# A one-column Silu on ScalarE ahead of the expert loop and at the head of each of its iterations

## The chip, the cores and the metric

One core of a Trainium2 chip (trn2) runs the whole kernel. The metric is the device time of one execution in microseconds. Five engines work side by side, each on its own queue of instructions: TensorE (PE), VectorE (DVE), ScalarE (ACT), GpSimd (POOL) and SyncE (SP), which here only issues transfers. They wait for each other through semaphores.

## The reference

The input is 256 frames of width 1024, with 16 learned tokens put ahead. Two layers follow. In each, a normed copy of the stream goes through one wide projection and three parallel mixers (attention with forget gates, a convolution module, causal pooling), which are gated, summed, projected and added. Then comes a feed-forward part: dense in the first layer, and in the second the one that this case is about, two of eight experts for each token:

```python
logits = hf @ w_router + b_router
top_v, top_i = lax.top_k(logits, 2)
gates = softmax(top_v)
combine = sum(one_hot(top_i, 8) * gates[..., None], axis=1)
for e in range(8):
    y = (silu(hf @ w_e_gate[e]) * (hf @ w_e_up[e])) @ w_e_down[e]
    out = out + combine[:, e:e + 1] * y
```

An expert has a gate and an up matrix of 1024 x 3584 and a down matrix of 3584 x 1024, in float32.

## The kernel before

**Blocks.** All weights stream from DRAM in blocks of 1 MB (128 partitions x 2048 numbers, `raw`). So that TensorE can multiply float32 with little loss, each block is split in two: ScalarE copies `raw` to the rounded `w_hi` (a Copy activation, line 1272 in the expert loop), and VectorE subtracts it from `raw` to give `w_lo` (line 1672). TensorE then multiplies `w_hi` with the high and the low part of the activations, and `w_lo` with the high part: 12 matmuls of 512 columns for each block (line 1008). There are seven `raw` buffers and three pairs `w_hi`/`w_lo`. A copy to `w_hi` therefore waits until TensorE has finished the block three before (`wait_split_used`).

**The expert loop.** The program sorts tokens into jobs of one expert and up to 128 tokens. The number of jobs is known only on the chip, so every engine reads it (`value_load`, on ScalarE line 1263) and runs a hardware loop (`Fori`) over the jobs. In this run there are nine. One job takes 42 blocks, in seven steps: step i has two gate blocks, two up blocks, and the two down blocks of step i-1. The first four blocks of an iteration (numbered from 0 here) are two of gate and two of up, the next two are gate blocks of step 1.

**Order on ScalarE.** ScalarE runs its instructions in the order of the program. Ahead of the loop it has split the first three blocks (`AHEAD = 3`, line 1256). In the body it copies block 3, then waits until both gate blocks are multiplied and applies Silu to the product in PSUM (line 1280, 128 x 512), copies further blocks, and so on through the steps; `act_hi` (line 1285) is the high part of the hidden activations. At the end of the body it copies the first three blocks of the next job (`high_parts(EB + AHEAD - 1)`), and then, once the last down block is multiplied, scales the two halves of the result out of PSUM into `ytok` (line 1294). Then the next iteration begins with the copy of its block 3.

**Other engines.** TensorE multiplies a block when VectorE has counted up `lo_ready`; nothing else holds it at the start of an iteration but `x_ready`. SyncE fetches a block into a `raw` buffer as soon as VectorE has used it (line 628). VectorE multiplies Silu's result with the up product (line 1735), and GpSimd scatters `ytok` to DRAM.

**Tables of ScalarE.** An activation function needs a table that holds it. The program names no tables: the toolchain puts an ACT_TABLE_LOAD where it finds one needed, and the profile shows it under the line of the activation behind it. Ahead of the expert loop the functions are Sqrt (line 1249), Exp (line 1251) and then Copies (lines 1256 to 1261); in the loop only Copy and Silu occur. Line 1130 already has a one-column activation of the same kind as the change adds, a Sqrt to `root_warm` ahead of each norm.

Of the kernel before, what the change touches and what calls it, by code (L numbers as in the profile page):

```python
# [8 lines left out]
ACT = mybir.ActivationFunctionType  # L9
# [6 lines left out]
P = 128  # L16
# [71 lines left out]
def trunk_program(nc, shapes, h0, constants, norm_ffn, w_in, w_attn_o, w_conv_o, w_pool_o, w_out, w_ff_gate, w_ff_up,  # L88
                  w_ff_down, w_e, xs_rows, f_rows, out):

    _, SEQ, D = shapes["x"]
    META = shapes["meta"][0]
    DEPTH, _, IN_W = w_in.shape
    HD = shapes["q_norm"][1]
    ATT_W = w_attn_o.shape[1]
# [122 lines left out]
    with ctx:  # L220
        def sb(name, shape, dt=F32):
            return ctx.enter_context(nc.sbuf_tensor(name, shape, dt))
# [12 lines left out]
        ones = sb("ones", [P, P])  # L235
# [30 lines left out]
        qgain = sb("qgain", [P, 2])  # L266
        eps = sb("eps", [P, 2])
        root_warm = sb("root_warm", [P, 1])
        nmax = sb("nmax", [P, 2, 3])
        rsum = sb("rsum", [P, 2, 3])  # L270
        rinv = sb("rinv", [P, 2, 3])
# [220 lines left out]
        def block_parts(name):  # L492

            n = index[name]
            _, _, k, c = blocks[n]
            return [w[:, n % SPLIT, 0:k * c].rearrange("p (k n) -> p k n", k=k) for w in (w_hi, w_lo)]
# [78 lines left out]
        def wait_split_used(eng, job, b):  # L575


            eng.wait_ge(split_used, job * EB + (b + 1 + SPLIT))
# [519 lines left out]
        def _(act_e):  # L1098
            a_ = nc.scalar.activation
# [161 lines left out]
            a_(ytok[:, 0:1], ones[:, 0:1], ACT.Copy).then_inc(y_taken, 2)  # L1261
            act_e.wait_ge(routed, 3)
            jobs = act_e.value_load(n_jobs[0:1, 0:1], min_val=EXPERTS, max_val=MAX_JOBS)
            with act_e.Fori(0, jobs) as job:
                split = [AHEAD]

                def high_parts(upto):

                    for b in range(split[0], upto + 1):
                        act_e.wait_ge(landed[b % RAW], job * (16 * (EB // RAW)) + 16 * (b // RAW + 1))  # L1270
                        wait_split_used(act_e, job, b - SPLIT)
                        a_(w_hi[:, b % SPLIT, :], raw[:, b % RAW, :], ACT.Copy).then_inc(hi_ready, 1)  # L1272
                        split[0] = b + 1

                for i in range(FB + 1):
                    if i < FB:
                        end = epos["g", i, 1]
                        high_parts(end + 2)
                        wait_split_used(act_e, job, end)
                        a_(esilu[:, i % 2, :], psum[i % 2][:, :], ACT.Silu).then_inc(silu_done, 1)  # L1280
                    if i == FB:
                        high_parts(EB - 1)
                    if i > 0:
                        act_e.wait_ge(turn_done, job * FB + i)
                        a_(act_hi[:, (i - 1) % 2, :], psum[3][:, :], ACT.Copy).then_inc(turn_high, 1)
                for u in range(2):
                    act_e.wait_ge(x_turned, job * 2 + (u + 3))
                    a_(xg_hi[:, u * BANK:(u + 1) * BANK], psum[4 + u][:, :], ACT.Copy).then_inc(x_high, 1)
                high_parts(EB + AHEAD - 1)
                act_e.wait_ge(s_out, job * 16 + 16 * N_OUT)  # L1290
                act_e.wait_ge(slots_ready, job * 5 + 5)
                for half in range(2):
                    wait_split_used(act_e, job, EB - 1)
                    a_(ytok[:, half * BANK:(half + 1) * BANK], psum[6 + half][:, :], ACT.Copy, scale=gate_now[:, 0:1]).then_inc(y_taken, 1)  # L1294
# [487 lines left out]
```

## Time and profile before

| | |
|---|---|
| runs, us | 1868.81, 1872.03, 1872.62 (median 1872.03) |
| profiled execution | 1869.08 us, span 1867.3 us from its first instruction to its last |
| mean granted TensorE clock | 0.977 of full speed |
| TensorE matmul | 1782.4 us busy, 95% of the span |
| VectorE | 1411.1 us, 76% |
| ScalarE | 1148.6 us, 62% |
| largest group on VectorE | `w_lo` at line 1672, 381 of 2290 ns |
| largest group on ScalarE | `w_hi` at line 1272, 378 of 1919 ns |

The span is what one execution shows between the first and the last instruction; the 1.8 us between it and the execution's own time lie around it. Shares are averages over the whole span. The expert loop begins at about 743 us and takes the rest. Times in rows of a timeline are microseconds from the start of the span.

### The profile page before, as it was taken

The page shows a single profiled execution, that of the slowest core. Times are in us where ns is not written, and L with a number is a line of the kernel's source. Part 1 is how long each engine was busy: PE and PEld are TensorE (multiplying, and loading weights), DVE is VectorE, ACT ScalarE, POOL GpSimd, SP SyncE. Part 2 cuts the span into 40 slices and gives each one's busy share as a digit, 9 for nine tenths or more (in the row PEclk, how much of TensorE's full clock was granted, in tenths as well). Part 3 has the DMA queues.
Part 4 walks back from the last instruction along what each step waited for, and adds up shares of the span by engine and source line. Part 5 has one row for each costly group of instructions (what it writes and reads, how often), then busy time and mean ns, then how long its engine had stood idle before and what let it go on. Part 6 is the DMA issues. An engine that isn't in the chain of part 4 may idle for free.

```text
span 1867.3 us, 26245 instructions
## 1 busy us (share of the span) xinstructions
PE 1782.4 (95%) x9882; PEld 1529.7 (82%) x9882; DVE 1411.1 (76%) x1400; ACT 1148.6 (62%) x1002; POOL 336.5 (18%) x130
## 2 busy tenths in 40 slices
PE   7899989999889988999999999999999999999997
PEld 6788889999878878887887887878878778788785
DVE  7984553550698465888888888888888888888887
ACT  4344443443434443777777777777787777777775
POOL 0224216778022510010100100101001001010010
PEclk9999999999999998999999999999999999999998
DMA  6442334555444336999999999999999999999994
GB/s 218 150 136 91 129 121 158 170 169 183 134 151 135 113 113 259 367 362 355 373 372 355 372 354 370 376 354 365 372 360 373 353 369 371 358 366 368 363 376 176
DMA packets 144253, 514.12 MB, mean 275 GB/s; under 512 B 8208, under 2 KB 81984, under 8 KB 95424
## 3 DMA queue, kind: packets, MB, share of 16 engines
q1 hardware_dynamic: 140208, 498.80, 72.2%
q0 software_dynamic: 3984, 14.45, 2.8%
q8 instruction: 44, 0.72, 0.2%
q14 instruction: 17, 0.14, 0.0%
HBM read 505.34 MB, written 7.88 MB: 275 GB/s over the span
## 4 chain that ended last, share of the span: by engine, by line
PE 60%; ACT 4%; DVE 4%; issue 2%; DMA 0%; ACTq 0%; POOL 0%; POOLq 0%; DVEq 0%
PE bank L1008 52%; PE bank L761 4%; PE bank L1053 1%; ACT w_hi L1272 1%; DVE w_lo L1672 1%; DVE bank L1457 1%; ACT L1280 1%; ACT L1272 1%; ACT ytok L1294 0%; PE bank L1063 0%; ACT w_hi L1107 0%; DVE w_lo L1326 0%; DVE gates L1554 0%; PE bank L1026 0%; DMA out_y<-ytok,slot_now 0%
## 5 line engine op out<-in xcount | busy, mean ns | idle before, releaser
L1672 DVE TENSOR_TENSOR w_lo<-raw,w_hi 128x2048 fp32r<-128x2048 f32 x381 | 869.8, 2290 | 145.6 <-ACT w_hi L1272 143.9
L1272 ACT ACTIVATE w_hi<-raw 128x2048 fp32r<-128x2048 f32 x378 | 724.4, 1919 | 226.4 <-PE bank L1008 226.3
L1008 PE MATMUL bank<-w_hi,xg_hi 128*128 128x512 f32 x1008 | 404.5, 401 | 8.8 <-DVE w_lo L1672 7.7
L1008 PE MATMUL bank<-w_hi,xg_lo 128*128 128x512 f32 x1008 | 398.9, 396 | 0.0
L761 PE MATMUL bank<-hn_hi,w_hi 128*128 128x272 f32 (+1 forms) x1152 | 345.3, 300 | 20.2 <-DVE hn_lo L1350 8.6
L761 PE MATMUL bank<-hn_hi,w_lo 128*128 128x272 f32 (+1 forms) x1152 | 335.8, 291 | 0.0
L761 PE MATMUL bank<-hn_lo,w_hi 128*128 128x272 f32 (+1 forms) x1152 | 335.4, 291 | 0.0
L689 POOL TENSOR_TENSOR w_lo<-raw,w_hi 128x2048 fp32r<-128x2048 f32 (+1 forms) x53 | 241.4, 4570 | 250.4 <-ACT w_hi L1107 250.4
L1008 PE MATMUL bank<-w_lo,xg_hi 128*128 128x512 f32 x1008 | 276.0, 395 | 0.0
L761 PEld LDWEIGHTS bank<-hn_hi,w_hi 128*128 128x128 f32 x1152 | 222.2, 193 | 28.7 <-issue 18.9
L1008 PEld LDWEIGHTS bank<-w_hi,xg_hi 128*128 128x128 f32 x1008 | 189.4, 188 | 58.5 <-DVE w_lo L1672 14.7
L1107 ACT ACTIVATE w_hi<-raw 128x2048 fp32r<-128x2048 f32 (+1 forms) x92 | 173.2, 1887 | 91.5 <-PE bank L761 53.7
L1008 PEld LDWEIGHTS bank<-w_lo,xg_hi 128*128 128x128 f32 x1008 | 189.3, 188 | 45.8
L1008 PEld LDWEIGHTS bank<-w_hi,xg_lo 128*128 128x128 f32 x1008 | 189.6, 188 | 42.8
L761 PEld LDWEIGHTS bank<-hn_lo,w_hi 128*128 128x128 f32 x1152 | 223.4, 194 | 0.5
L761 PEld LDWEIGHTS bank<-hn_hi,w_lo 128*128 128x128 f32 x1152 | 222.7, 193 | 0.0
L727 POOL TENSOR_TENSOR held<-spare 128x1 f32<-128x1 f32 x18 | 26.9, 1493 | 1048.7 <-ACT ytok L1294 536.6
L1008 PE MATMUL bank<-w_hi,act_hi 128*128 128x512 f32 x504 | 200.6, 398 | 0.0
L1008 PE MATMUL bank<-w_hi,act_lo 128*128 128x512 f32 x504 | 199.3, 395 | 0.0
L1008 PE MATMUL bank<-w_lo,act_hi 128*128 128x512 f32 x504 | 158.7, 396 | 0.0
L1326 DVE TENSOR_TENSOR w_lo<-raw,w_hi 128x2048 fp32r<-128x2048 f32 x39 | 89.0, 2284 | 47.9 <-ACT w_hi L1107 47.9
L1008 PEld LDWEIGHTS bank<-w_lo,act_hi 128*128 128x128 f32 x504 | 94.7, 188 | 22.8
(267 smaller groups left out, 1802.0 us busy)
## 6 DMA issues: line engine op xcount, KB each, us to landing
raw<-in_w_e SPq DMA_DIRECT2D x381, 1024.0 KB, 7.1
raw<-in_w_in SPq DMA_DIRECT2D x42, 1024.0 KB, 5.1
raw<-in_w_ff_gate SPq DMA_DIRECT2D x11, 1024.0 KB, 5.3
raw<-in_w_ff_up SPq DMA_DIRECT2D x11, 1024.0 KB, 5.2
raw<-in_w_ff_down SPq DMA_DIRECT2D x10, 1024.0 KB, 5.0
raw<-in_w_out SPq DMA_DIRECT2D x8, 1024.0 KB, 4.8
raw<-in_w_attn_o SPq DMA_DIRECT2D x4, 1024.0 KB, 4.9
fbm<-f_rows POOLq DMA_DIRECT2D x2, 1088.0 KB, 6.7
```

Of the source, the lines that this page charges most:

```text
L689: pool.tensor_tensor(block_shape(w_lo, n % SPLIT, n), block_shape(raw, n % RING, n), block_shape(w_hi, n % SPLIT, n).bitcast(F32), ALU.sub ...
L727: pool.tensor_tensor(held[:, :], spare[:, 0:1], spare[:, 1:2], ALU.add).then_inc(held_step, 1)
L761: mm = nc.tensor.matmul(bank[:, t0:L], w_part[:, kt, c0:c0 + P], x, start=(kt == 0 and n == 0), stop=(kt == kts - 1 and n == 2))
L1008: mm = nc.tensor.matmul(bank[:, :], lhs, w[:, k, c:c + BANK], start=(first and n == 0), stop=(last and n == total - 1))
L1053: tr = nc.tensor.transpose(psum[3][:, f * P:(f + 1) * P], ehid[:, f * P:(f + 1) * P], ident[:, :])
L1107: a_(block_shape(w_hi, n % SPLIT, n), block_shape(raw, n % RING, n), ACT.Copy).then_inc(block_high, 1)
L1272: a_(w_hi[:, b % SPLIT, :], raw[:, b % RAW, :], ACT.Copy).then_inc(hi_ready, 1)
L1280: a_(esilu[:, i % 2, :], psum[i % 2][:, :], ACT.Silu).then_inc(silu_done, 1)
L1326: v.tensor_tensor(block_shape(w_lo, n % SPLIT, n), block_shape(raw, n % RING, n), block_shape(w_hi, n % SPLIT, n).bitcast(F32), ALU.subtra ...
L1457: steps.did(v.reciprocal(bank[:, 0:L], bank[:, 0:L]))
L1672: v.tensor_tensor(w_lo[:, b % SPLIT, :], raw[:, b % RAW, :], w_hi[:, b % SPLIT, :].bitcast(F32), ALU.subtract).then_inc(lo_ready, 1)
```

## The change

A tile of two columns is added, and two activations on ScalarE. One stands between the reading of the job count and the loop, one is the first instruction in the loop's body. Both apply Silu to a column of the constant `ones`; nobody reads what they write, and they neither wait for a semaphore nor raise one.

```diff
@@ -266,6 +266,7 @@
         qgain = sb("qgain", [P, 2])
         eps = sb("eps", [P, 2])
         root_warm = sb("root_warm", [P, 1])
+        silu_warm = sb("silu_warm", [P, 2])
         nmax = sb("nmax", [P, 2, 3])
@@ -1261,7 +1262,9 @@
             a_(ytok[:, 0:1], ones[:, 0:1], ACT.Copy).then_inc(y_taken, 2)
             act_e.wait_ge(routed, 3)
             jobs = act_e.value_load(n_jobs[0:1, 0:1], min_val=EXPERTS, max_val=MAX_JOBS)
+            a_(silu_warm[:, 0:1], ones[:, 0:1], ACT.Silu)
             with act_e.Fori(0, jobs) as job:
+                a_(silu_warm[:, 1:2], ones[:, 0:1], ACT.Silu)
                 split = [AHEAD]
 
                 def high_parts(upto):
```

## Rows read from the trace of the kernel before

**Rows 1.** The page: busy times of the engines, and clock and DMA in 40 slices.
```profile
PE 1782.4 (95%) x9882; PEld 1529.7 (82%) x9882; DVE 1411.1 (76%) x1400; ACT 1148.6 (62%) x1002; POOL 336.5 (18%) x130
...
PEclk9999999999999998999999999999999999999998
DMA  6442334555444336999999999999999999999994
```

**Rows 2.** Waits of TensorE in the loop, 743 to 1867 us: total us, times, longest.
```profile
PE bank L1008 <- DVE w_lo L1672: 7.7, 16, 0.6
```

**Rows 3.** Instructions of lines 1272 and 1280: durations in ns, first and last start.
```profile
L1272 ACT ACTIVATE w_hi<-raw x378: 1902/1920/1927, 746.5 to 1853.6; 128x2048 fp32r<-128x2048 f32 x189
L1272 ACT ACT_TABLE_LOAD  x9: 1283/1283/1283, 743.0 to 1733.2; - x9
...
L1280 ACT ACT_TABLE_LOAD  x9: 1283/1283/1283, 748.4 to 1736.5; - x9
```

**Rows 4.** Timeline of TensorE, first iteration: first matmul of blocks 1, 3 and 4.
```profile
746.30 0.39 PE L1008 MATMUL bank<-w_hi,xg_hi 128*128 128x512 f32 x1
...
751.90 0.39 PE L1008 MATMUL bank<-w_hi,xg_hi 128*128 128x512 f32 x1
...
754.70 0.40 PE L1008 MATMUL bank<-w_hi,xg_hi 128*128 128x512 f32 x1
```

**Rows 5.** Timeline of TensorE, second iteration: first matmul of blocks 0, 2, 3, 4, 5.
```profile
865.52 0.39 PE L1008 MATMUL bank<-w_hi,xg_hi 128*128 128x512 f32 x1
...
871.12 0.39 PE L1008 MATMUL bank<-w_hi,xg_hi 128*128 128x512 f32 x1
...
874.40 0.50 PE L1008 MATMUL bank<-w_hi,xg_hi 128*128 128x512 f32 x1 [0.32 <-DVE w_lo L1672]
...
878.11 0.49 PE L1008 MATMUL bank<-w_hi,xg_hi 128*128 128x512 f32 x1 [0.64 <-DVE w_lo L1672]
...
881.01 0.40 PE L1008 MATMUL bank<-w_hi,xg_hi 128*128 128x512 f32 x1
```

**Rows 6.** Timeline of ScalarE from the end of the first iteration into the second.
```profile
867.54 1.25 ACT L1294 ACTIVATE ytok<-bank,gate_now 128x512 f32<-128x512 f32 x2
868.81 1.28 ACT L1272 ACT_TABLE_LOAD   x1
870.10 1.92 ACT L1272 ACTIVATE w_hi<-raw 128x2048 fp32r<-128x2048 f32 x1
872.04 1.28 ACT L1280 ACT_TABLE_LOAD   x1
873.33 0.60 ACT L1280 ACTIVATE esilu<-bank 128x512 f32<-128x512 f32 x1
873.83 5.59 ACT L1272 ACTIVATE w_hi<-raw 128x2048 fp32r<-128x2048 f32 x3
```

**Rows 7.** Timeline of VectorE in the same stretch: blocks 3, and 4 with 5.
```profile
872.06 2.29 DVE L1672 TENSOR_TENSOR w_lo<-raw,w_hi 128x2048 fp32r<-128x2048 f32 x1 [2.09 <-ACT w_hi L1272]
875.77 4.50 DVE L1672 TENSOR_TENSOR w_lo<-raw,w_hi 128x2048 fp32r<-128x2048 f32 x2 [1.42 <-ACT w_hi L1272]
```

**Rows 8.** Timeline of ScalarE where it enters the loop.
```profile
742.43 0.19 ACT L1261 ACTIVATE ytok<-ones 128x1 f32<-128x1 f32 x1
743.02 1.28 ACT L1272 ACT_TABLE_LOAD   x1 [0.40 <-issue]
746.50 1.92 ACT L1272 ACTIVATE w_hi<-raw 128x2048 fp32r<-128x2048 f32 x1 [2.20 <-PE bank L1008]
```

**Rows 9.** Groups of ScalarE by line: table loads of Exp and Ln in the mixers.
```profile
L1154 ACT ACT_TABLE_LOAD x2 | 2.6, 1283 | 0.0
L1156 ACT ACT_TABLE_LOAD x2 | 2.6, 1283 | 0.0
```

**Rows 10.** Waits of the DMA queue, and time to landing of line 628's loads in the loop.
```profile
SPq L628 <- DVE w_lo L1672: 875.8, 373, 4.6
...
DMA to landing us min/median/max: 5.7/7.1/10.7
```

## The prediction

> **What bounds the kernel now.** I read the page first: TensorE is busy 95% of the span, its granted clock is near full in all slices, and ScalarE and VectorE are at 62% and 76% [rows 1]. So TensorE sets the time, and ScalarE work counts only where TensorE ends up waiting for it. Next the waits of TensorE inside the expert loop: one kind recurs, for the low part `w_lo` from VectorE (line 1672), 7.7 us in 16 stops [rows 2]. Then the table loads: nine at line 1272 (the first high-part copy of an iteration) and nine at line 1280 (the first Silu of an iteration), each 1283 ns [rows 3]. The second of those at line 1280 starts at 872.04 [rows 6] and the ninth at 1736.5 [rows 3]: 864.46 us for seven iterations, a period of 123.49. Sixteen stops in nine iterations are two at each of the eight passages from one iteration to the next. That is where the loads stand.
>
> How much TensorE really loses there is read from the starts of the weight blocks. The undisturbed pitch is 2.80 us: in the first iteration, where the three blocks split ahead of the loop give cover, blocks 1, 3 and 4 start at 746.30, 751.90 and 754.70, 5.60 for two and 2.80 for one [rows 4]. In the second iteration block 0 starts at 865.52 and block 2 at 871.12, on pitch. Block 3 is due at 873.92 and starts at 874.40 (0.48 late); block 4, due 2.80 after that at 877.20, starts at 878.11 (0.91 late); block 5, due at 880.91, starts at 881.01 (0.10 late, the cost of filling the pipe again) [rows 5]. Together 1.49 us per passage, more than the 0.96 that the idle marks show (0.32 and 0.64), because the ends of matmuls are modelled. For eight passages that is **11.9 us**, the most that any edit of these loads can give back.
>
> Who makes them late: ScalarE. It ends the two copies of `ytok` at 868.79 (867.54 and 1.25), loads a table from 868.81 to 870.09, copies block 3 from 870.10, loads again from 872.04 to 873.32, runs the Silu at 873.33, and copies block 4 at 873.83 [rows 6]. VectorE subtracts block 3 from 872.06 to 874.35 and starts block 4 at 875.77 [rows 7]; TensorE follows within 0.05 us of the ends. So block 3's start trails its copy's start by 4.30 us (870.10 to 874.40), block 4's by 4.28 us (873.83 to 878.11).
>
> **The change, part by part.**
>
> The Silu at the head of the body. It is one column wide and becomes the first activation of the loop's block. The load at line 1272 then fetches Silu's table instead of some other that merely holds Copy. Copies and Silus share a table: of the 378 copies at line 1272 nearly all run after a Silu, and only nine, the first of each iteration, have a load ahead of them [rows 3]. So the load at line 1280 has nothing left to fetch and goes: nine of 1.28 us off ScalarE, eight of them where it matters. The one-column activation costs 0.19 us by its nearest row, the one-column Copy at line 1261, and an activation overlaps the one before by 0.10 us (the Silu from 873.33 lasts 0.60, the next copy starts at 873.83) [rows 6, 8]. I take 0.10 us net; the bounds are 0, if it is wholly overlapped, and 0.19, if nothing of it does.
>
> Does the head's own load go too? That is the one real question. With a Silu ahead of the loop, both ways into the body come with Silu's table loaded. In the kernel before they disagree (Exp's ahead of the loop, Silu's at the end of a pass), so the rows can't tell a toolchain that forgets at a loop's edge from one that compares the edges. I take **forgets**: a load was placed for a Copy, though Copy runs after any load in these rows, and one that reasons across the edge might have seen that. Exp and Ln on neighbouring lines get a load each as well [rows 9]: the placing looks at one function at a time. That is short-sighted, and fits forgetting.
>
> The Trainium skill (ScalarE activation tables: per-element evaluation and per-set limits, section on table sets in the compiler and the runtime) says loads are placed per block, by the greedy longest run. Per block agrees with the load that each iteration has at its head. The longest run does not: by it the head's load would already have been Silu's, the load of line 1280 would not exist, and the edit would cost 8 x 0.10 = 0.8 us and give nothing. The trace has that load nine times, so this part is set aside and has no chance of its own.
>
> The timeline of a passage then, on the clock of [rows 5 to 7]: `ytok` ends at 868.79, load 868.81 to 870.09, warm Silu at 870.10, block 3's copy at 870.20. Block 3 on TensorE at 870.20 + 4.30 = 874.50, 0.58 late against 873.92. The real Silu follows the copy as before, now with no load: it starts 1.82 to 1.92 us after the copy, at about 872.05; block 1 ended near 871.12, so its bank is ready. Block 4's copy starts 0.50 later at 872.55 and ends at 874.47; VectorE ends block 3 at 874.45 and block 4 at about 876.75. Block 4 is due at 877.30 and refill (0.10) puts it at 877.40: not late for its data. Block 5's copy can follow at once and is never late. A passage loses 0.58 + 0.10 = 0.68 instead of 1.49: **0.81 us less, 6.5 us in eight**. What is late next is still block 3, held by the head's load behind `ytok`.
>
> The Silu ahead of the loop. It adds a load (1.28) and 0.2 us once, after the job count is read. Before, ScalarE loaded from 743.02 to 744.30 and then stood idle for 2.20 us until TensorE had left block 0's buffer, and copied block 3 at 746.50 [rows 8]. Added are 1.28 and twice 0.2: 1.7 us under a cover of 2.20. Cost nil; if the cover fell short by the whole 1.7, block 3, which was on pitch there [rows 4], would be late by less than that, once, under 0.1%.
>
> No step is moved, no semaphore and no DMA is added, and nobody waits for the new activations but ScalarE's own queue behind them. The two new columns shift addresses of later tiles and cost nothing that a row shows.
>
> **Sum.** The profiled execution took 1869.08 us (span 1867.3). Less 6.5: **1862.6 us**. The median of the runs, 1872.03, is 2.95 above the profiled one; on that footing the same sum gives 1865.5.
>
> **The rivals.**
>
> A, no load is left in the loop. The edges agree and the toolchain compares them. Then `ytok` ends at 868.79, the warm Silu overlaps, and block 3's copy starts at about 868.90, ready on TensorE at 873.20 against 873.92 due. The real Silu waits for block 1 (871.12) and starts at about 871.35, block 4's copy at 871.85, ready at 876.15 against 876.72. Nothing is late: all 1.49 x 8 = 11.9 us come back, 1857.2 (1860.1 on the median's footing). For it: ScalarE does enter the body with one and the same table on both ways. Against it: the needless load for a Copy.
>
> B, something else holds the pitch and the time stays. The candidate is DMA, with a busy share of 9 tenths or more in most slices of the loop [rows 1]. If it were the limit, the shorter passages would be given back as waits for `raw`, and the time would stay at 1869.1 (on the median's footing 1872.0). Against: the DMA queue waits for VectorE to free a buffer, 875.8 us in 373 stops, and a block lands in 7.1 us, at most 10.7 [rows 10], while seven buffers at 2.80 us turn round in 19.6 us; and the first iteration ran on pitch with the same blocks.
>
> C, slower. If the load at the head is set at the block's entry for its own sake, and the warm Silu adds its own behind it, both stand ahead of block 3's copy. That copy starts at 870.10 + 1.28 + 0.10 = 871.48, block 3 on TensorE at 875.78, 1.86 late, block 4 then not late: 1.96 per passage with refill, 0.47 more than before, 3.8 us in all, 1872.8 (1875.8 on the median's footing). The point from which it decides is 870.10 + 0.91 = 871.01: a copy of block 3 later than that loses more than block 4 gains. For: the profile can't show why the head's load stands there. Against: it carries line 1272, the line of the first activation, and all others carry the line of a function that needed one.
>
> **How the numbers follow.** Forecast (one load per iteration) 0.45, A 0.35, B 0.10, C 0.08, left over 0.02. A measurement of this kernel can tell about 0.2%, 3.7 us. The forecast (6.5 us) and A (11.9 us) lie beyond it, so faster is 0.80; B and the leavings make same 0.12; C makes slower 0.08. The range reaches down to A's 1857.2 less 1 us of scatter, 1856, and up to the forecast on the footing of the highest run, 1872.62 - 6.5 = 1866.1, plus 8 x 0.09 = 0.7 if nothing of the warm Silu overlaps, and 1.5 us of scatter (the three runs lie within 3.8): 1868.3. B and C are what is left out.
>
> **What would show it.** Nine loads inside the loop rather than eighteen (and one ahead of it), all under the warm Silu's line, none under 1280: the forecast. None inside and one ahead: A. In either, block 4 of each later iteration starts 2.80 to 2.90 us after block 3; block 3 starts 8.98 us after block 0 in the forecast and 8.40 in A (8.88 before). TensorE's waits for `w_lo` should fall from 16 stops to 8, or to none. The period should go from 123.49 to 122.68, or to 122.0. Wrong: a period that stays although the loads went (B: look for waits for a landing), loads side by side at the head (C), or a late block 3 in the first iteration.

## The result and the profile after

The changed kernel takes 1838.47 us (median of four runs, 1838.01 to 1838.90) against 1872.32 for the kernel before, measured with it: a ratio (changed to before) of 0.982, 95% interval 0.981 to 0.984. That is 33.9 us less where 6.5 were forecast, and below the low end of the range, 1856.0. The profiled executions are 1869.08 and 1838.90, 30.2 us apart. Beside the experiments below, the kernel before has medians of 1869.7 to 1870.7, about 2 us lower than here; each experiment's ratio is to the kernel before as measured beside it.

ScalarE first, at the same passage as [rows 6] (its timeline; the changed kernel's line numbers are one to three higher):

```profile
866.45 1.24 ACT L1297 ACTIVATE ytok<-bank,gate_now 128x512 f32<-128x512 f32 x2
867.59 0.19 ACT L1267 ACTIVATE silu_warm<-ones 128x1 f32<-128x1 f32 x1
867.68 1.91 ACT L1275 ACTIVATE w_hi<-raw 128x2048 fp32r<-128x2048 f32 x1
870.12 0.60 ACT L1283 ACTIVATE esilu<-bank 128x512 f32<-128x512 f32 x1 [0.53 <-PE bank L1009]
870.61 1.92 ACT L1275 ACTIVATE w_hi<-raw 128x2048 fp32r<-128x2048 f32 x1
```

No load stands in the passage. The warm Silu takes 0.19 us, of which 0.09 delays the copy. The real Silu now waits 0.53 us for TensorE, where before TensorE waited for what came behind it. The groups of ScalarE by line have one load near the loop, ahead of it:

```profile
L1265 ACT ACT_TABLE_LOAD x1 | 1.3, 1283 | 0.2 <-issue 0.2
...
L1267 ACT ACTIVATE silu_warm<-ones 128x1 f32<-128x1 f32 x9 | 1.8, 202 | 0.0
```

TensorE's waits in the stretch that holds the loop (735 us to the end) have no row for `w_lo` any more, which answers to [rows 2]:

```profile
PE bank L1027 <- DVE xs L1694: 2.3, 1, 2.3
PE bank L1009 <- DVE xg_lo L1682: 1.2, 1, 1.2
```

So rival A's loads came true. But A ends at 1857.2, and 18 us more are gone. The starts of blocks show where. These are the first matmuls of blocks 0, 3, 4 and 5 of the second iteration, as in [rows 5]:

```profile
864.43 0.39 PE L1009 MATMUL bank<-w_hi,xg_hi 128*128 128x512 f32 x1
...
872.67 0.39 PE L1009 MATMUL bank<-w_hi,xg_hi 128*128 128x512 f32 x1
...
875.41 0.39 PE L1009 MATMUL bank<-w_hi,xg_hi 128*128 128x512 f32 x1
...
878.16 0.39 PE L1009 MATMUL bank<-w_hi,xg_hi 128*128 128x512 f32 x1
```

Block 3 starts 8.24 us after block 0, three times 2.75, not 8.40; the blocks behind it follow at 2.74 and 2.75. **The pitch, the distance from the start of a block to the next, is 2.75 us instead of 2.80**, also in the first iteration, where nothing was late before. Its blocks 2 and 3, to set against [rows 4]:

```profile
750.03 0.39 PE L1009 MATMUL bank<-w_hi,xg_hi 128*128 128x512 f32 x1
...
752.77 0.39 PE L1009 MATMUL bank<-w_hi,xg_hi 128*128 128x512 f32 x1
```

Where other work of TensorE stands between two blocks, their distance falls by as much (3.15 to 3.10 us). The page shows a drop of TensorE's busy time, at the same number of instructions, 9882, and the same mean granted clock (0.977):

```profile
PE 1759.6 (96%) x9882; PEld 1532.0 (83%) x9882; DVE 1403.8 (76%) x1400; ACT 1130.7 (62%) x995; POOL 326.4 (18%) x130
```

The drop is 22.8 us. Fewer stops alone account for little of it: e2 below, without stops but at the old pitch, is busy 1777.2 us, 5.2 less than the kernel before, and e1, with the stops and the new pitch, 1765.0, which is 17.4 less. Most of it is that the matmuls themselves follow each other faster. Weight loads still take 188 ns each. The period of an iteration, read from the first and the last `ytok` (866.45 and 1825.31, eight periods), is 119.86 us instead of 123.49.

### The profile page after: what moved, and what is told of

It is laid out like the page before. It is cut to its first block, busy times and chain, and to the rows that moved or that the text cites. A ratio compares the mean times of both kernels' runs of the same rounds, so it can differ in the third digit from the quotient of the medians.

```text
span 1837.0 us, 26247 instructions
## 1 busy us (share of the span) xinstructions
PE 1759.6 (96%) x9882; PEld 1532.0 (83%) x9882; DVE 1403.8 (76%) x1400; ACT 1130.7 (62%) x995; POOL 326.4 (18%) x130
## 4 chain that ended last, share of the span: by engine, by line
PE 65%; DVE 3%; ACT 1%; issue 1%; DMA 0%; ACTq 0%; POOL 0%; POOLq 0%; DVEq 0%
PE bank L1009 57%; PE bank L762 4%; PE bank L1054 1%; DVE bank L1460 1%; PE bank L1064 0%; ACT w_hi L1108 0%; DVE w_lo L1329 0%; PE bank L1027 0%; DMA out_y<-ytok,slot_now 0%; PE bank L872 0%; ACT gates L1220 0%; PE bank L895 0%; PE bank L896 0%; DVE gates L1557 0%; PE bank L1016 0%
## 5 line engine op out<-in xcount | busy, mean ns | idle before, releaser
L1009 PE MATMUL bank<-w_hi,xg_hi 128*128 128x512 f32 x1008 | 399.8, 397 | 1.2 <-DVE xg_lo L1682 1.2
L1009 PE MATMUL bank<-w_hi,xg_lo 128*128 128x512 f32 x1008 | 394.2, 391 | 0.0
L762 PE MATMUL bank<-hn_hi,w_hi 128*128 128x272 f32 (+1 forms) x1152 | 346.3, 301 | 20.4 <-DVE hn_lo L1353 8.6
L1009 PE MATMUL bank<-w_lo,xg_hi 128*128 128x512 f32 x1008 | 272.0, 392 | 0.0
```

The costliest lines, as they stand in the source:

```text
L762: mm = nc.tensor.matmul(bank[:, t0:L], w_part[:, kt, c0:c0 + P], x, start=(kt == 0 and n == 0), stop=(kt == kts - 1 and n == 2))
L1009: mm = nc.tensor.matmul(bank[:, :], lhs, w[:, k, c:c + BANK], start=(first and n == 0), stop=(last and n == total - 1))
```

## The experiments

What else can the edit have changed? It allocates a tile. Tiles in this kernel are laid one behind another, in steps of 32 bytes per partition, so two new columns push every tile that is placed later up by 32: `raw`, and behind it all tiles of the mixers and the experts. `w_hi`, `w_lo` and `hT` are placed earlier and stay. For places the text gives the start of a tile in its partition, modulo 512: `w_hi` at 128; `raw` and what TensorE takes as weights in the loop (`xg_hi`, `xg_lo`, `act_hi`, `act_lo`) at 288 before and at 320 after. TensorE's moving operand there is `w_hi` or `w_lo`.

### The two parts of the edit apart

**e1, the tile alone.**

```diff
         root_warm = sb("root_warm", [P, 1])
+        silu_warm = sb("silu_warm", [P, 2])
```

> The tile silu_warm is allocated, neither Silu is added: the seven raw buffers and all expert tiles behind them lie 32 bytes higher, at multiples of 64, as in the changed kernel, and the table loads stay as in the kernel before. Theory 'addresses' (the block pitch fell from 2.80 to 2.75 us because of where the tiles lie): pitch 2.75, nine loads at each of lines 1272 and 1280, stops at the passages stay, 1872.3 less 9 x 42 x 0.05 = 19 us, about 1853. Theory 'tables' (the pitch fell because the loop no longer loads tables or because the stops are gone): pitch stays 2.80, time 1872 as before.

Measured: 1852.4 us, ratio 0.991 (0.989 to 0.992), pitch 2.75, 18 loads in the loop. "Addresses" holds. The stops at the passages stay, and grow a little (timeline of TensorE, second iteration, starts of blocks 3 and 4):

```profile
872.75 0.50 PE L1009 MATMUL bank<-w_hi,xg_hi 128*128 128x512 f32 x1 [0.47 <-DVE w_lo L1673]
...
876.46 0.50 PE L1009 MATMUL bank<-w_hi,xg_hi 128*128 128x512 f32 x1 [0.68 <-DVE w_lo L1673]
```

They are 0.47 and 0.68 against 0.32 and 0.64 in [rows 5]: with faster blocks ScalarE has less time before it is late. A passage then costs 1.76 us (period 121.62, against 119.86 in the changed kernel), not 1.49.

**e2, both Silus, no tile moved.**

```diff
-        root_warm = sb("root_warm", [P, 1])
+        root_warm = sb("root_warm", [P, 3])
...
+            a_(root_warm[:, 1:2], ones[:, 0:1], ACT.Silu)
             with act_e.Fori(0, jobs) as job:
+                a_(root_warm[:, 2:3], ones[:, 0:1], ACT.Silu)
```

> Both Silus as in the change, written to two new columns of root_warm, whose tile grows from one column to three without moving any other tile. Theory 'addresses': no loads in the loop, no stops, but the pitch stays 2.80: 1.49 x 8 = 11.9 us less, about 1860.4. Theory 'tables': everything that the change gave, pitch 2.75, about 1838.5.

Measured: 1857.54, ratio 0.993 (0.992 to 0.995), pitch 2.80, no wait for `w_lo`. The period is 122.00, so a passage gives back 1.49 us as read from [rows 5], and the edit without its tile is worth 12.2 us. "Tables" falls: the loads and the stops are gone and the pitch stays.

**e3, only the Silu at the head.**

```diff
             with act_e.Fori(0, jobs) as job:
+                a_(root_warm[:, :], ones[:, 0:1], ACT.Silu)
```

> Only the Silu at the head of the body, no tile moved. The two ways into the body then come with different tables (Exp's and Silu's), so one load should stand at the head of each iteration. This is the timeline that the forecast worked out: passage loss 0.68 instead of 1.49 us, 6.5 us less than before, about 1865.8, block 3 some 8.98 us after block 0. If a load that has left the head costs nothing because the gap is closed some other way: 11.9 less, 1860.4.

Measured: 1863.14, ratio 0.997 (0.995 to 0.998), 6.6 us less than the 1869.71 beside it. This is the timeline that the prediction had worked out for its likeliest case. ScalarE at the passage:

```profile
867.63 1.25 ACT L1295 ACTIVATE ytok<-bank,gate_now 128x512 f32<-128x512 f32 x2
868.89 1.28 ACT L1265 ACT_TABLE_LOAD   x1
870.19 0.20 ACT L1265 ACTIVATE root_warm<-ones 128x1 f32<-128x1 f32 x1
870.30 1.90 ACT L1273 ACTIVATE w_hi<-raw 128x2048 fp32r<-128x2048 f32 x1
872.10 0.58 ACT L1281 ACTIVATE esilu<-bank 128x512 f32<-128x512 f32 x1
872.58 3.71 ACT L1273 ACTIVATE w_hi<-raw 128x2048 fp32r<-128x2048 f32 x2
```

And TensorE, the starts of blocks 0, 3 and 4:

```profile
865.61 0.39 PE L1008 MATMUL bank<-w_hi,xg_hi 128*128 128x512 f32 x1
...
874.58 0.50 PE L1008 MATMUL bank<-w_hi,xg_hi 128*128 128x512 f32 x1 [0.41 <-DVE w_lo L1673]
...
877.48 0.40 PE L1008 MATMUL bank<-w_hi,xg_hi 128*128 128x512 f32 x1
```

Block 3 comes 8.97 us after block 0 (8.98 was worked out), block 4 is late only by the refill, and the waits for `w_lo` are eight instead of sixteen. The period is 122.67 (122.68 was worked out).

**e4, only the Silu ahead of the loop.**

```diff
+            a_(root_warm[:, :], ones[:, 0:1], ACT.Silu)
             with act_e.Fori(0, jobs) as job:
```

> Only the Silu ahead of the loop, no tile moved. Theory 'edges compared': both ways into the body come with Silu's table, so no load is left in the loop although its first activation is a Copy, and the Silu at the head is not needed: as e2, about 1860.4. If the placing forgets at the loop's edge: a load for the first Copy and one for the first Silu stay, 1872.

Measured: 1857.58, ratio 0.994 (0.992 to 0.995), the same as e2, period 122.00. At the passage no load and no warm Silu:

```profile
867.70 1.25 ACT L1295 ACTIVATE ytok<-bank,gate_now 128x512 f32<-128x512 f32 x2
868.83 1.92 ACT L1273 ACTIVATE w_hi<-raw 128x2048 fp32r<-128x2048 f32 x1
```

So the table that is loaded ahead of the loop decides. All five kernels so far look as if the toolchain compared the two ways into the body. Where both bring Silu's table (e2, e4, the changed kernel), even a Copy at the head gets no load. Where they bring different ones, there is a load for the first activation, be it a Copy (the kernel before) or a Silu (e3). Beside a Silu ahead of the loop, the one at the head does nothing for the time (e2 and e4 differ by 0.04 us); alone it gives 6.6 us. The Trainium skill (ScalarE activation tables: per-element evaluation and per-set limits, section on table sets in the compiler and the runtime) says that loads are placed per block. The loop's body in e4 is that of the kernel before, so by that rule it would have kept its two loads. It has none, and the measurement decides.

### Which tile, and what about its place

**e5 to e8.** e5 and e6 take e1's tile with 16 and with 24 columns (everything behind it up by 64 and by 96 bytes). e7 and e8 move tiles apart:

```diff
# e7
+        top["experts"] += 32
         xg_hi = at("experts", "xg_hi", [P, D], F32R)
# e8
         where = {}
+        top["experts"] = base + 32
         raw = at("experts", "raw", [P, RAW, HB])
-        top["mixers"] = top["ffn"] = base + 4 * RING * HB
+        top["experts"] += 32
+        top["mixers"] = top["ffn"] = base + 64 + 4 * RING * HB
```

> A tile of 16 columns in place of the two of silu_warm, no Silu added: raw and the expert tiles lie 64 bytes higher than in the kernel before, so they start at 32 past a multiple of 64 again. Theory 'multiple of 64': pitch back at 2.80, time as before, about 1870. Theory 'the shift itself' or 'distance from the tiles that did not move': pitch 2.75 as in e1, about 1852.

> A tile of 24 columns, no Silu added: raw and the expert tiles lie 96 bytes higher, at multiples of 128 (in e1 they are at multiples of 64 that are none of 128). Theory 'multiple of 64': as e1, about 1852.4. If 128 is what counts, faster than e1; if 64 beyond a multiple of 128 is what counts, as before, 1870.

> Only the tiles behind xrow move by 32 bytes: xg_hi, xg_lo, act_hi, act_lo (what TensorE loads as weights in the expert loop, at multiples of 64 now) and the small ones behind them; raw stays at 32 past a multiple of 64. No Silu added. Theory 'stationary operand': pitch 2.75, about 1852.4. Theory 'raw' (the transfers' writes and the two engines that read raw get out of TensorE's way): pitch 2.80, about 1870.

> The counterpart: raw moves by 32 bytes to a multiple of 64, everything behind it by 64 bytes, so xg and act stay at 32 past a multiple of 64. No Silu added. Theory 'raw': pitch 2.75, about 1852.4. Theory 'stationary operand': pitch 2.80, about 1870. Anything between in e7 and e8 together means that both have a share.

Measured: e5 1869.04 (ratio 1.000, 0.999 to 1.001), e6 1845.69 (0.987, 0.985 to 0.988), e7 1852.30 (0.991, 0.989 to 0.992), e8 1868.95 (1.000, 0.999 to 1.000). Pitches 2.80, 2.72, 2.75, 2.80. e7 gives what e1 gave, so the weights' tiles carry all of it, and `raw`, which the transfers fill and two engines read, none. e6 is faster than e1, so a multiple of 64 is not all that counts.

**e11, gate and up blocks without down blocks.**

```diff
+        top["experts"] += 32
         xg_hi = at("experts", "xg_hi", [P, D], F32R)
...
+        top["experts"] += 32
         act_hi = at("experts", "act_hi", [P, 2, BANK], F32R)
```

> The kernel before with xg_hi and xg_lo moved by 32 bytes to a multiple of 64, and act_hi and act_lo by 64, so that those stay at 32 past one. No Silu. Theory 'stationary operand': gate and up blocks (28 of 42 in an iteration, xg as weights) at 2.75, halves of down blocks (act as weights) still at 1.40; two thirds of the 17.3 us that e1 gained, about 1858.5. A common cause for all blocks would show both at the same rate.

Measured: 1859.29, ratio 0.995 (0.993 to 0.997). Blocks with `xg` as weights are at 2.75, halves of down blocks at 1.40, in one and the same loop (1.37 in e1). First matmuls of two up blocks in a row, and then of two halves of down blocks in a row:

```profile
748.62 0.39 PE L1010 MATMUL bank<-w_hi,xg_hi 128*128 128x512 f32 x1
...
751.37 0.39 PE L1010 MATMUL bank<-w_hi,xg_hi 128*128 128x512 f32 x1
...
767.04 0.40 PE L1010 MATMUL bank<-w_hi,act_hi 128*128 128x512 f32 x1
...
768.45 0.40 PE L1010 MATMUL bank<-w_hi,act_hi 128*128 128x512 f32 x1
```

The gain follows the place of the very tile that is being loaded as weights.

**e9 and e10, the changed kernel with its weights' tiles moved further** (`top["experts"] += 64` and `+= 192` ahead of `xg_hi`):

> The changed kernel, with xg_hi, xg_lo, act_hi and act_lo moved up by another 64 bytes to multiples of 128. Theory 'where the stationary operand starts' (pitch 2.80 at 32 past a multiple of 64, 2.75 at 64, 2.72 at 128): pitch 2.72, 42 x 9 x 0.025 = 9 us at most below the changed kernel's 1838.5, at least the 6.7 by which e6 stands below e1: 1829 to 1832. If e6's further gain came from another tile (raw or the moving side): 1838.5 stays.

> As e9, but the four tiles start at multiples of 512, the size of one weight slice of 128 float32 columns. If what counts stops at 128: as e9. If each doubling goes on helping: pitch under 2.72 and another 5 us or more.

Measured: e9 1830.89, ratio 0.979 (0.978 to 0.981), 7.6 us below the changed kernel. e10 1854.83, ratio 0.992 (0.991 to 0.994), 16 us above it. First matmuls of two blocks in a row, e9 and then e10:

```profile
862.64 0.39 PE L1010 MATMUL bank<-w_hi,xg_hi 128*128 128x512 f32 x1
...
865.36 0.39 PE L1010 MATMUL bank<-w_hi,xg_hi 128*128 128x512 f32 x1
```

```profile
869.91 0.40 PE L1010 MATMUL bank<-w_hi,xg_hi 128*128 128x512 f32 x1
...
872.69 0.40 PE L1010 MATMUL bank<-w_hi,xg_hi 128*128 128x512 f32 x1
```

2.72 against 2.78 (e10's median is 2.79). Neither has a wait for `w_lo`. My theory that a start at a higher multiple of two is better fell here: e10's tiles start at multiples of 512, and it is nearly as slow as e2 (1857.54), where no tile moved. That left the distance from the other operand, `w_hi`.

**e13 to e16, absolute place or distance.** e13 and e14 move the weights' tiles by 320 and 448 bytes. e15 and e16 put 128 bytes ahead of `w_hi` (`w_pad = sb("w_pad", [P, 32])`), which moves everything, and then place `xg_hi` at 0 and at 384.

> The changed kernel with xg and act at 128 past a multiple of 512, the same as w_hi: a multiple of 128 as in e9, but distance 0 from w_hi modulo 512 where e9 has 256. Theory 'multiple of 128, and e10 is an exception of the absolute place 0': pitch 2.72, 1831. Theory 'relative to w_hi' (the farther from it modulo 512 the better: 160, 192, 224, 256, 384 gave 2.80, 2.75, 2.80, 2.72, 2.79): 2.80 or more, 1857 or slower.

> The changed kernel with xg and act at 256 past a multiple of 512, distance 128 from w_hi, as e10 has it on the other side (384, which is -128). Theory 'relative': as e10, 2.79, 1855. Theory 'absolute, multiple of 128 but not of 512': 2.72, 1831.

> w_hi, w_lo and all tiles behind them 128 bytes higher, xg and act at a multiple of 512 as in e10. Distance from w_hi 256 as in e9. Theory 'relative': 2.72, 1831. Theory 'absolute': 2.79 as e10, 1855.

> w_hi, w_lo and all tiles behind them 128 bytes higher, xg and act at 384 past a multiple of 512 as in e9. Distance from w_hi 128. Theory 'absolute': 2.72, 1831. Theory 'relative': as e14, 2.79.

Measured: pitches 2.72, 2.79, 2.72, 2.79. Both theories fell as stated: e14, e15 and e16 came out as "relative" said and not as "absolute" did, and e13 the other way round. e15 has the weights where e10 has them; first matmuls of two blocks in a row of e15, 2.72 apart:

```profile
868.65 0.39 PE L1011 MATMUL bank<-w_hi,xg_hi 128*128 128x512 f32 x1
...
871.37 0.39 PE L1011 MATMUL bank<-w_hi,xg_hi 128*128 128x512 f32 x1
```

**e12 and e17, two more distances.** e12 moves the weights' tiles by 128 bytes. e17 puts 32 bytes ahead of `w_hi` and 64 ahead of `xg_hi`, so both start at 32 past a multiple of 64.

> The changed kernel with xg and act at 448 past a multiple of 512: distance 320 from w_hi, 64 modulo 256, where the changed kernel has 192 (-64). Theory 'distance modulo 256, the same both ways': pitch 2.75 and 1838.5, as the changed kernel. Theory 'it just gets worse with distance from 256 upward' (256: 2.72, 384: 2.79): between, 2.75 to 2.76 too, so this run confirms a value and does not part the two; a value at 2.72 or 2.79 would break both.

> The changed kernel with w_hi and w_lo 32 bytes higher (at 160 past a multiple of 512) and xg and act at 416: distance 256 as in e9, but both start at 32 past a multiple of 64. Theory 'distance alone': pitch 2.72, 1831. Theory 'a start at a multiple of 64 is needed too' (160 and 224 both gave 2.80, 192 gave 2.75): 2.80, 1858, or more, since now the moving operand is off as well.

All of them in one table. Places and distance (weights less `w_hi`) are modulo 512. The block is the median distance from the start of a gate or up block to the next start in the first iteration, over those with nothing else between and no late block (under 2.83 us). The iteration is a mean over eight; the time is the median of each kernel's runs. Times of different rows are from different batches of runs, between which the kernel before moved by up to 3 us; the iteration is the steadier measure.

| kernel | `w_hi` | weights | distance | loads in loop | block us | iteration us | time us |
|---|---|---|---|---|---|---|---|
| before | 128 | 288 | 160 | 18 | 2.80 | 123.49 | 1872.3 |
| e5 | 128 | 352 | 224 | 18 | 2.80 | 123.39 | 1869.0 |
| e8 | 128 | 352 | 224 | 18 | 2.80 | 123.37 | 1869.0 |
| e1 | 128 | 320 | 192 | 18 | 2.75 | 121.62 | 1852.4 |
| e7 | 128 | 320 | 192 | 18 | 2.75 | 121.60 | 1852.3 |
| e6 | 128 | 384 | 256 | 18 | 2.72 | 120.86 | 1845.7 |
| e11 | 128 | `xg` 320, `act` 352 | 192, 224 | 18 | 2.75 | 122.30 | 1859.3 |
| e3 | 128 | 288 | 160 | 9 | 2.80 | 122.67 | 1863.1 |
| e2, e4 | 128 | 288 | 160 | 0 | 2.80 | 122.00 | 1857.5, 1857.6 |
| changed | 128 | 320 | 192 | 0 | 2.75 | 119.86 | 1838.5 |
| e9 | 128 | 384 | 256 | 0 | 2.72 | 118.98 | 1830.9 |
| e12 | 128 | 448 | 320 | 0 | 2.80 | 121.98 | 1857.5 |
| e10 | 128 | 0 | 384 | 0 | 2.79 | 121.69 | 1854.8 |
| e13 | 128 | 128 | 0 | 0 | 2.72 | 118.99 | 1830.3 |
| e14 | 128 | 256 | 128 | 0 | 2.79 | 121.69 | 1855.4 |
| e15 | 256 | 0 | 256 | 0 | 2.72 | 118.99 | 1830.1 |
| e16 | 256 | 384 | 128 | 0 | 2.79 | 121.69 | 1854.9 |
| e17 | 160 | 416 | 256 | 0 | 2.72 | 118.98 | 1830.5 |

Three things are shown. First, distance and not place: e10 and e15 have the weights at the same place, e9 and e16 too, and the kernels of each pair are 24 to 25 us apart; e13, e15 and e9 have `w_hi` and the weights at three different pairs of places and are equally fast; e17, with both starts at 32 past a multiple of 64, is as fast as e9, so a round start is not needed. Second, the distances 0 and 256 give the shortest blocks and 128 and 384 give one and the same iteration of 121.69, so the pattern repeats after 256 bytes as far as these four distances show. My own form of the theory, that the farthest place modulo 512 is best, was wrong: e13 at distance 0 is among the fastest. Third, e12 broke both theories stated for it: 320, that is 64 past 256, is slow (2.80), while 192, 64 short of it, is not (2.75). The curve isn't the same both ways, and no theory here says what it is between the distances tried. The tiles placed right behind `w_hi` and `w_lo` moved with them in e15 and e17; that `w_hi` and `w_lo` are the ones that count is inferred from their being what TensorE streams.

**What stays open** is what inside TensorE does it. A weight load takes 188 ns in every one of these kernels, so only the spacing of the matmuls moves: 2.80, 2.75 or 2.72 us over the twelve of a block are 233, 229 or 227 ns. While one `xg` slice is loaded, a slice of `w_hi` streams, and the two reads getting in each other's way would fit; no run shows that directly. The Trainium skill (TensorE: Matmul & The Clock Gate, section on what each phase of a matmul is for) gives TensorE two independent read ports, one for each operand, and says that loading weights takes no bandwidth from the running matmul. By that rule alone the distance of the operands would not matter; here it is worth up to 3.0 us of an iteration (e9 against e12), and the measurement decides. Nor is it shown for other shapes: ahead of the loop, where TensorE streams 272 columns of `hn_hi` and the change moved that tile by the same 32 bytes, its 1152 matmuls with `w_hi` as weights are busy 345.3 us before and 346.3 after.

## Why the prediction was wrong

**The bound and the size of the stall: right.** TensorE sets the time, and the table loads cost 1.49 us per passage at the old pitch, 11.9 in all. e2 and e4 give 123.49 - 122.00 = 1.49 us and 12.2 and 12.1 us.

**What stays of the loads: the step "I take forgets" failed.** The rows of before could not tell the two, as the prediction said, and I chose the wrong one of them. The load for a Copy that I read as short-sightedness goes as soon as the two ways agree (e4). Where one load per iteration does stay, the worked timeline is exact: e3 differs from it by 0.01 us in block 3's start and in the period, and by 0.1 us in the total. Price of the wrong choice: 5.4 us. It was rival A, at 0.35, and its 11.9 us are what e2 shows.

**The shift of tiles: the step "cost nothing that a row shows" failed, and this is most of the miss.** It had no term, no bound and no rival. I named the move of the addresses and gave it zero because no row of one trace can show what another layout would do. That is no ground for zero; it was a term of unknown size, for a part of the edit that touches every matmul of the loop. Measured: 122.00 - 119.86 = 2.14 us per iteration, 19.3 in nine. The profiled execution lies 23.7 us under the 1862.6 that the sum gave: 19.3 for this step, 5.4 for the one above, less 1.0 that is explained next.

**The sum closes.** 11.9 for the passages and 19.3 for the pitch are 31.2; the loop begins 1.04 us later in the profiled execution (744.43 against 743.39 in the starts of its first matmul), which leaves 30.2, the difference of the two profiled executions. That start scatters from kernel to kernel (742.51 in e8, 748.80 in e6); what moves it is open. Taken by themselves the parts interact: e1 is worth 17.3 and e2 12.2, together 29.5, and at the new pitch the eight passages are worth 8 x (1.76 - 1.49) = 2.2 more.

**Smaller steps.** The warm Silu's net cost of 0.10 us held (0.09, 867.59 to 867.68). The load ahead of the loop takes the place of the first iteration's, so less was added than the 1.7 us of the prediction, and it is hidden: block 3 of the first iteration starts at 752.77, on pitch behind 750.03. Rival B (DMA as the limit) is out: e9's iterations are 4.5 us shorter than before with the same transfers, and no wait for a landing appears. Rival C (two loads at the head) did not occur. The range, 1856.0 to 1868.3, would have held e2, e3 and e4, that is the Silus without the tile.

## What to carry to other kernels

An edit that allocates a tile can be two edits. Before its effect is put down to what it does, time the allocation alone, or put the new columns where no other tile moves. In a kernel bound by matmuls like these it is worth trying the distance between the tile of weights and the tile that streams in steps of 32 or 64 bytes. Here 0 and 256 were best, and moving four tiles by 64 bytes (e9) took 7.6 us from a kernel that was already 33.9 us faster than before. For tables: make the set that is loaded ahead of a hardware loop the same that the body ends with; here, with only Copy and Silu in the body, one activation of one column ahead of the loop was enough (e4).

## What was not expected of the hardware

Matmuls with 128 x 128 weights and 512 columns, at nearly the same mean granted clock (0.974 to 0.978; 0.978 in both e9 and e12), follow each other at 233, 229 or 227 ns depending on the distance in bytes between the two operands' tiles, while the weight load's own duration stays at 188 ns. Two kernels that differ in this place alone, e12 and e9, are 26.6 us apart in 1857.5.
